# Weights of a transformer block stored tile by tile and loaded in 2 KB pieces instead of 8 and 24 KB rows

**Profile.** One profiled execution on the slowest core, in us unless ns is written; L12 is line 12 of the kernel. 1 busy time (PEld: TensorE's weight loads), 2 busy tenths in 40 slices (PEclk: granted clock), 3 DMA queues, 4 the chain that ended last, 5 costly groups with the idle time before them and its releaser, 6 DMA issues.

```text
span 676.0 us, 6783 instructions; the slowest of 8 cores (668.9 to 676.0 us)
## 1 busy us (share of the span) xinstructions
PE 586.4 (87%) x2578; PEld 451.5 (67%) x2578; DVE 531.9 (79%) x456; ACT 479.3 (71%) x456; POOL 52.8 (8%) x50
## 2 busy tenths in 40 slices
PE   5998998999998998978889787887888888787797
PEld 5986876787876767756766565665666666565474
DVE  4767777778899997997787786777877777787796
ACT  4667676587798898877677776666676666777575
POOL 2203095110100000000001000000000000000000
PEclk9999998999999997999799899989878788999889
DMA  8999999999999999899999999999999999999994
GB/s 237 336 334 345 340 329 338 343 334 300 318 296 334 346 343 336 310 314 340 341 339 344 343 343 346 343 344 346 342 349 337 342 344 347 343 344 336 332 344 160
DMA packets 20480, 222.76 MB, mean 330 GB/s; under 512 B 2400, under 2 KB 2656, under 8 KB 4064
## 3 DMA queue, kind: packets, MB, share of 16 engines
q1 hardware_dynamic: 20448, 222.33, 96.7%
HBM read 222.06 MB, written 0.26 MB: 329 GB/s over the span
## 4 chain that ended last, share of the span: by engine, by line
DMA 38%; PE 29%; DVE 15%; ACT 8%; POOL 4%; issue 4%; SPq 1%; ACTq 0%; POOLq 0%
DMA raw<-w_triples 30%; DVE w_lo L639 13%; PE bank L873 10%; DMA raw<-w 9%; PE bank L869 7%; ACT w_hi L455 6%; POOL bias L429 3%; PE bank L889 3%; PE bank L890 3%; PE bank L895 3%; PE bank L964 2%; POOL row_rs L410 1%; DVE prob L691 1%; DVE prob L706 0%; ACT sums L538 0%
## 5 line engine op out<-in xcount | busy, mean ns | idle before, releaser
L639 DVE TENSOR_TENSOR w_lo<-raw,w_hi 128x2048 fp32r<-128x2048 f32 (+1 forms) x211 | 472.7, 2266 | 115.3 <-ACT w_hi L455 113.7
L455 ACT ACTIVATE w_hi<-raw 128x2048 fp32r<-128x2048 f32 (+1 forms) x211 | 392.9, 1885 | 143.2 <-DMA raw<-w_triples 90.6
L873 PE MATMUL bank<-w_lo,h_in 128*128 128x512 f32 x352 | 108.1, 432 | 22.3 <-DVE w_lo L639 21.5
L869 PE MATMUL bank<-w_hi,h_in 128*128 128x512 f32 x352 | 109.3, 437 | 11.8 <-ACT w_hi L455 9.6
L873 PEld LDWEIGHTS bank<-w_lo,h_in 128*128 128x128 f32 x352 | 68.9, 206 | 53.5 <-DVE w_lo L639 39.6
L869 PEld LDWEIGHTS bank<-w_hi,h_in 128*128 128x128 f32 x352 | 70.9, 211 | 31.9 <-ACT w_hi L455 11.7
L964 PEld LDWEIGHTS bank<-consts,sums 128*128 128x128 f32 x352 | 48.9, 206 | 27.1 <-ACT sums L536 16.4
L964 PE MATMUL bank<-consts,sums 128*128 128x64 f32 x352 | 49.7, 288 | 17.6 <-ACT sums L536 12.5
L873 PE MATMUL bank<-w_lo,xs 128*128 128x512 f32 x192 | 54.7, 407 | 4.3 <-DVE w_lo L639 3.6
L889 PE MATMUL bank<-w_hi,xs 128*128 128x512 f32 (+1 forms) x144 | 55.8, 391 | 0.2 <-ACT w_hi L455 0.2
L869 PE MATMUL bank<-w_hi,xs 128*128 128x512 f32 x192 | 55.9, 413 | 0.0
(11 more groups left out here) (112 smaller groups left out, 448.0 us busy)
## 6 DMA issues: line engine op xcount, KB each, us to landing
raw<-w_triples SPq DMA_DIRECT2D x39, 3072.0 KB, 16.9
raw<-w SPq DMA_DIRECT2D x88, 1024.0 KB, 12.7
raw<-w SPq DMA_DIRECT2D x6, 512.0 KB, 14.9
x<-xT SPq DMA_DIRECT2D x4, 512.0 KB, 8.4
bias<-biases SPq DMA_DIRECT2D x1, 1536.0 KB, 21.4
consts<-small SPq DMA_DIRECT2D x1, 256.0 KB, 10.5
out<-outT SPq DMA_DIRECT2D x2, 128.0 KB, 8.4
consts<-small SPq DMA_DIRECT2D x1, 22.0 KB, 1.9
```

What stands on the lines that cost most here:

```text
L455: A(w_hi[:, u % HI_SLOTS, cs], raw_unit(raw, u)[:, cs], ACT.Copy).then_inc(hi_ready, 1)
L639: V.tensor_tensor(raw_unit(w_lo, u)[:, cs], raw_unit(raw, u)[:, cs], w_hi[:, u % HI_SLOTS, cs].bitcast(F32), ALU.subtract).then_inc(lo_rea ...
L869: M(bank[b.acc][:], operand(b, tile0 + q), hi[:, q * COLS:(q + 1) * COLS], start=tile0 + q == 0, stop=False)
L873: ins = M(bank[b.acc][:], operand(b, tile0 + q), lo[:, q * COLS:(q + 1) * COLS], start=False, stop=u == b.last and q == UNIT_KT - 1)
```

**Timings so far.**

| | before |
|---|---|
| median of 3 runs | 676.07 us (674.62 to 694.18) |
| the profiled execution: its time, its span | 677.94 us, 676.0 us |
| spans of the 8 cores | 668.9 to 676.0 us |
| granted TensorE clock, mean of a core | 0.944 to 0.975 |
| busy share: PE, PEld, DVE, ACT, POOL | 87%, 67%, 79%, 71%, 8% |
| DMA | 222.76 MB in 20480 packets, mean 330 GB/s |

**Computes.**

```python
xn = rms_norm(h, norm_mix_g)
q_a, k_a, v_a, q_b, k_b, v_b, g_a, g_b = split(xn @ w_in)           # 2048 -> 8448 columns
o_a = mixer_a(q_a, k_a, v_a, ...)                                   # windowed, chunked attention with a sink
o_b = mixer_b(q_b, k_b, v_b, ...)                                   # chunked attention, relative bias
merged = sigmoid(g_a) * (o_a @ w_branch_a) + sigmoid(g_b) * (o_b @ w_branch_b)
h = h + merged @ w_out
hn = rms_norm(h, norm_ffn_g)
h = h + (silu(hn @ w_ffn_gate) * (hn @ w_ffn_up)) @ w_ffn_down      # 2048 -> 5632 -> 2048
```

**Patch.** In DRAM the weights of a core become one array `w` of tiles, [units x 4, 128, 512], without padding: a tile is 256 KB in one stretch, partition after partition, and a unit is four tiles on end. A load takes its tiles with the partition outermost, so that each partition receives four pieces of 2 KB per unit (twelve for three units at once), which stand 256 KB apart in DRAM and side by side in SBUF. The bytes, the order, the number of loads, their places and the waits stay as they are. The full diff, without the host's lines on argument names:

```diff
--- before.py
+++ after.py
@@ -35,8 +35,6 @@
 HALVED = 3
 
 TRIPLES = range(81, 198)
-ROW_PAD = P * 8
-
 X_PARTS = 4
 X_KT = KT // X_PARTS
 XW = 9 * C
@@ -137,7 +135,7 @@
 PAIR_AT = tuple(range(28, 46, 3)) + tuple(range(46, 66, 2))
 
 
-def build(nc, xT, small, bias_in, w, w_triples, out):
+def build(nc, xT, small, bias_in, w, out):
     blocks, own_blocks, block_of = plan()
     ending = {b.last: b for b in blocks}
     first_of = {(b.kind, b.n): b for b in blocks}
@@ -147,7 +145,7 @@
     NPAIR = len(PAIR_AT)
     pair_at = {u: i for i, u in enumerate(PAIR_AT)}
     last_gb, last_out = first_of["gb", 3], first_of["out", 3]
-    assert NU == w.shape[0] + 3 * w_triples.shape[0] and HALVED <= SLOTS and len(TRIPLES) == 3 * w_triples.shape[0]
+    assert NU * UNIT_KT == w.shape[0] and HALVED <= SLOTS
     assert SLOTS % 3 == 0 and TRIPLES[0] % 3 == 0
 
     with ExitStack() as ctx:
@@ -293,9 +291,13 @@
             number = u + (u - (NU - HALVED))
             return [(slice(0, UNIT // 2), number), (slice(UNIT // 2, UNIT), number + 1)]
 
-        def of_own(u):
-
-            return u if u < TRIPLES[0] else u - len(TRIPLES)
+        def tiles_of(u, first, last):
+
+            return w[u * UNIT_KT + first:u * UNIT_KT + last].rearrange("q p c -> p q c")
+
+        def places(u, first, last):
+
+            return raw_unit(raw, u)[:, first * COLS:last * COLS].rearrange("p (q c) -> p q c", c=COLS)
 
         def unit_landed(u):
 
@@ -373,16 +375,17 @@
                     if u % 3 == 0:
                         sp.wait_ge(unit_used, u - SLOTS + 3)
                         place = u % SLOTS
-                        sp.dma_start(raw[:, place:place + 3, :].rearrange("p u c -> p (u c)"),
-                                     w_triples[(u - TRIPLES[0]) // 3][:, 0:3 * UNIT]).then_inc(triple_landed[place // 3], 16)
+                        sp.dma_start(raw[:, place:place + 3, :].rearrange("p u (q c) -> p (u q) c", c=COLS),
+                                     tiles_of(u, 0, 3 * UNIT_KT)).then_inc(triple_landed[place // 3], 16)
                     continue
                 if u >= SLOTS:
                     sp.wait_ge(unit_used, u - SLOTS + 1)
                 if u < NU - HALVED:
-                    sp.dma_start(raw_unit(raw, u), w[of_own(u)][:, 0:UNIT]).then_inc(landed[u % SLOTS], 16)
+                    sp.dma_start(places(u, 0, UNIT_KT), tiles_of(u, 0, UNIT_KT)).then_inc(landed[u % SLOTS], 16)
                     continue
                 for cs, n in pieces(u):
-                    sp.dma_start(raw_unit(raw, u)[:, cs], w[of_own(u)][:, cs]).then_inc(half_landed[n - (NU - HALVED)], 16)
+                    first, last = cs.start // COLS, cs.stop // COLS
+                    sp.dma_start(places(u, first, last), tiles_of(u, first, last)).then_inc(half_landed[n - (NU - HALVED)], 16)
             for n in range(OB):
                 sp.wait_ge(out_ready, n + 1)
                 sp.dma_start(out[:, groups(n), :], outT[:, groups(n), :]).then_inc(out_stored, 16)
@@ -1004,11 +1007,6 @@
     return weight.reshape(-1, P, weight.shape[1])
 
 
-def padded(rows):
-
-    return np.ascontiguousarray(np.pad(rows, ((0, 0), (0, 0), (0, ROW_PAD))))
-
-
 def stream(weights):
 
     qa, kv, qb = HEADS * C, 2 * KVH * C, HEADS * C
@@ -1051,15 +1049,12 @@
         order = np.roll(np.arange(D), -j * OUT)
         flat = stream({"in": tiled(w_in[order]), "ba": tiled(w_ba), "bb": tiled(w_bb), "out": tiled(w_out[:, order]),
                        "gate": tiled(w_gate[order]), "up": tiled(w_up[order]), "down": tiled(w_down[:, order])})
-        units = flat.reshape(P, -1, UNIT)
-        single = [u for u in range(units.shape[1]) if u not in TRIPLES]
-        triples = units[:, TRIPLES[0]:TRIPLES[-1] + 1].reshape(P, -1, 3 * UNIT).transpose(1, 0, 2)
-        streams.append((padded(units[:, single].transpose(1, 0, 2)), padded(triples), order))
+        streams.append((np.ascontiguousarray(flat.reshape(P, -1, COLS).transpose(1, 0, 2)), order))
 
     in_maps = []
     for core in range(CHUNKS * HALVES):
         c, j = core // HALVES, core % HALVES
-        body, triples, order = streams[j]
+        body, order = streams[j]
         tokens = np.concatenate([np.arange(C) + C * ((c - d) % CHUNKS) for d in range(CHUNKS)])
         xT = x[tokens].T[order].reshape(X_PARTS, X_KT, P, S).transpose(0, 2, 1, 3)
         mask = np.where(np.arange(S) // C <= c, 0.0, NEG).astype(np.float32)
...
```

More of the change, by code:

```diff
@@ L1070 @@
         in_maps.append({"xT": np.ascontiguousarray(xT.reshape(X_PARTS, P, X_KT * S)), "small": np.ascontiguousarray(small),
-                        "biases": biases, "w": body, "w_triples": triples})
+                        "biases": biases, "w": body})
     nc = bacc.Bacc("TRN2", target_bir_lowering=False, num_devices=1)
     args = [nc.dram_tensor(name, in_maps[0][name].shape, F32, kind="ExternalInput").ap()
-            for name in ("xT", "small", "biases", "w", "w_triples")]
+            for name in ("xT", "small", "biases", "w")]
     out = nc.dram_tensor("out", [P, OT, C], F32, kind="ExternalOutput").ap()
```

**Estimate beforehand.** The prediction took the weight stream (one load queue on 16 DMA engines) as the bound. It set a small piece cost against a small gapless gain and kept a small loss: 676 + 4 = 680 us, 8 times in 10 between 658 and 724 us.

**After the run.** Run time went up by 7.7%.

With the weights stored tile by tile and loaded in pieces of 2 KB the kernel takes 728.16 us (727.47 to 731.88) against 676.88 us before: 1.0773 times as long (95% interval 1.0755 to 1.0791), 51.3 us slower.

The account below looks back on a forecast made before the run.

Parts of the forecast that it names:

- The kernel is bound by its stream, and a change of the rate moves the end almost in full: From 300 to 640 us: weight loads take 3.07 us a unit; compute takes over only below about 2.5 us.
- A 2 KB piece takes about 97 ns, 1.6% over the pace: On each DMA engine: 4 KB pieces took 174 ns; with 20 ns fixed, 2 KB takes 97, against 95 to keep pace.
- The 6780 pieces per engine of the sum: Over the whole weight stream: 10 ns more on each of 6780 pieces per engine would be 68 us.
- The gapless layout might lift the rate and offset the small cost: In the load stream: data without gaps could lift the rate towards 374 GB/s; at 350 GB/s, about 661 us.
- The 4 us that were left as a small loss: On the whole time: the net loss kept after setting piece cost against gapless gain, 676 + 4 = 680 us.
- the two terms: In the load stream: 2 KB pieces 1.6% over the pace, against a gapless rate of 350 GB/s giving about 661 us.
- The strongest slower way: On each DMA engine: some 30 of 174 ns fixed, 2 KB takes 102 ns, about 720 us; slower by over 2%: 0.38.
- A longer issue hides: At the load queue: 16.9 us to landing shows another load always queued ahead, so longer issue costs nothing.

**Why the forecast missed.**

The kernel became 51.3 us slower because every piece holds a DMA engine for about 9 ns on top of the time for its bytes, and the change gives each engine 5592 pieces more (109952 packets against 20480, over 16 engines). The place of the pieces in DRAM has a small part at most: with the old padded rows kept and read in 2 KB pieces the kernel took 722.98 us, and with large rows but without padding 678.02 us. The 5 us between 722.98 and 728.16 stand in a wider spread of the cores (708.3 to 726.0 us with the tiles, 715.4 to 721.2 in the old rows); the mean span is 719.3 us in one and 718.8 in the other.

**The cost of a piece.** In the long stretch from 300 to 600 us the wall time of 16 engines divided by the data packets (those that report a load's end taken off) gives the time of a piece (the slowest core of each profiled execution):

| piece | data packets | ns per piece | line through 1 KB and 24 KB |
|---|---|---|---|
| 24 KB (before) | 4185 | 1146.9 | 1146.9 |
| 4 KB tiles | 23744 | 202.2 | 199.2 |
| 2 KB (the change) | 45045 | 106.6 | 104.5 |
| 2 KB in the old rows | 45555 | 105.4 | 104.5 |
| 1 KB tiles | 84112 | 57.1 | 57.1 |

The line is 47.4 ns per KB (346 GB/s over 16 engines) and 9.7 ns per piece. The rows between its ends lie 0.9 to 2.0% above it; the 4 KB and 1 KB kernels ran on a chip where the kernel before took 681.95 us, 0.9% more. Taken as means of all eight cores the times are 1148.4, 200.2, 104.4, 104.1 and 56.8 ns, and the line is 9.3 ns and 47.5 ns per KB: both 2 KB rows then lie within 0.2% of it and the 4 KB row 0.5% above. The whole time follows the count:

| kernel | pieces more per engine | us slower | ns per piece |
|---|---|---|---|
| the change, 2 KB | 5592 | 51.3 | 9.2 |
| old rows in 2 KB pieces | 5592 | 46.9 | 8.4 |
| tiles of 4 KB rows | 2264 | 17.5 | 7.7 |
| tiles of 1 KB rows | 12248 | 111.3 | 9.1 |
| only the singly loaded units in 2 KB pieces | 2160 | 19.1 | 8.8 |

The last row supports the count less than it seems to, as a part of its 19.1 us stands in a stretch whose 24 KB pieces were not changed, and is not explained.

With the cost of a piece known, the sum is one line: 5592 pieces x 9 ns = 50 us.

Point by point:

- *The kernel is bound by its stream, and a change of the rate moves the end almost in full.* Right for the long stretch, where 3.39 us of the stream stand against 2.68 us of TensorE, though its granted clock fell from 0.91 to 0.85 there. The start loses too, but less than by the count: on the mean of the eight cores the changed kernel issues its first load of three units at 278.3 us against 269.7, 8.6 us later, where 1944 pieces more per engine (24 for each of the first 81 units) at 9 ns would be 17.5 us.
- *A 2 KB piece takes about 97 ns, 1.6% over the pace.* This is the step that failed. It was read from 4 KB pieces in the last 9 us of loading of the kernel before, at 374 GB/s, of whose 174 ns some 20 might be fixed. So 2 KB was 20 ns fixed and 77 ns of bytes, at 426 GB/s; by the line above it is 9.7 ns fixed and 94.8 ns of bytes, and 106.6 ns were measured. The fixed part was guessed at twice its size, and the bytes 18 ns too cheap. (The 6780 pieces per engine of the sum are 6722 by the packets of the trace, which changes little.) Those 9 us were no sample of the loaded stream, because in the last four of them the neighbouring core was running out of work. DMA queues of the kernel before in the same two windows of each core's own time, 660 to 662 and 662 to 664 us, core 0 and then core 1:

```profile
DMA packets 223, 0.83 MB, mean 414 GB/s; under 512 B 21, under 2 KB 21, under 8 KB 223
...
DMA packets 232, 0.84 MB, mean 420 GB/s; under 512 B 27, under 2 KB 27, under 8 KB 232
```

```profile
DMA packets 88, 0.15 MB, mean 75 GB/s; under 512 B 14, under 2 KB 64, under 8 KB 88
...
DMA packets 1, 0.02 MB, mean 8 GB/s; under 512 B 0, under 2 KB 0, under 8 KB 0
```

  Core 0 rises to 414 to 420 GB/s as core 1 stops; from 656 to 660 us, while core 1 still loaded, it had 346 GB/s. On cores 4 and 5, which end nearly together, the same pieces show no such rise. Their queues from 658 to 661 us, core 4 and then core 5:

```profile
DMA packets 280, 1.02 MB, mean 341 GB/s; under 512 B 31, under 2 KB 31, under 8 KB 279
...
DMA packets 287, 1.05 MB, mean 350 GB/s; under 512 B 31, under 2 KB 31, under 8 KB 287
```

  While both cores of a pair load, each has about 342 GB/s, and that is the price of the bytes here.
- *The gapless layout might lift the rate and offset the small cost.* It did not. Large rows without padding ran at 340 GB/s, and 2 KB pieces took 104.1 ns in the old rows and 104.4 ns in tiles (means of eight cores). The 4 us that were left as a small loss between the two terms were not worked out from them: 1.6% of 676 us is 11 us to one side, 661 us is 15 us to the other.
- *The strongest slower way: 30 ns fixed per piece, 102 ns, about 720 us.* The right side and nearly the right size, but by luck, from the wrong split: 30 ns and 72 ns of bytes, where the line gives 9.7 and 94.8. I gave it less weight than the two small terms that were set against each other, and the range ended at 724 us, 4 us short.
- *A longer issue hides.* This holds in the case where it can be read alone: with 4 KB pieces the issues of three units took at most 368 ns on all eight cores, as against 328 before, and a loss of 7.7 ns per piece was there all the same. With 2 KB pieces some issues take several microseconds (on core 0 of the changed kernel 5102 ns at most for three units, 2774 ns at the median for one), but the 16 engines of core 1 still show a DMA share of 0.99 from 60 to 270 us and of 0.98 from 300 to 640 us.

**The piece cost is of the same order when a core loads alone.** In the changed kernel core 1 goes on loading 2 KB pieces while core 0 ends; its DMA queues at 704 to 708 and 708 to 711 us, and core 0's in the same two windows:

```profile
DMA packets 826, 1.61 MB, mean 402 GB/s; under 512 B 40, under 2 KB 40, under 8 KB 826
...
DMA packets 600, 1.16 MB, mean 386 GB/s; under 512 B 35, under 2 KB 35, under 8 KB 600
```

```profile
DMA packets 181, 0.30 MB, mean 75 GB/s; under 512 B 17, under 2 KB 65, under 8 KB 180
...
DMA packets 0, 0.00 MB, mean 0 GB/s; under 512 B 0, under 2 KB 0, under 8 KB 0
```

Alone, 2 KB take 82.9 ns (7 us x 16 over 1351 pieces) and 4 KB 157.2 ns (4 us x 16 over 407): 74.3 ns for the second 2 KB, so 8.6 ns per piece remain. These are windows of a few microseconds: taken singly they leave between 4 and 14 ns. The constant is of the size of that of the long stretch, while the bytes pass at about 440 GB/s alone and 346 with a loading neighbour. So the rate that two loading cores share does not swallow the cost of the pieces: in the long stretches, where both cores load, the two add up. Why they add up (in the engine's own handling of a piece, in the memory that serves it, or in the write to SBUF) no run here separates.

Of the shared rate, the Trainium skill's "HBM Reference", Specifications (TRN2) and the paragraph below it, says that the two cores of a pair share a bandwidth, with about 358 GB/s for each and about 425 for one that streams alone; the trace agrees in kind, with 342 and 420 GB/s. The Trainium skill's "DMA: Bandwidth & Descriptors", section Specifications, gives 512 B as the least transfer for full rate, and its section Why small descriptors are slow names a fixed overhead per packet. A fixed cost per piece is measured here as well, though no run shows that it is that overhead. The threshold does not hold in this kernel: with 4 KB pieces it is 2.7% slower, and with 1 KB pieces it takes 793.26 us (one run) against 681.95.

**What to carry to other kernels.**

In a kernel bound by its loads, count the contiguous pieces per DMA engine and multiply by the cost of a piece (about 9 ns here); add it to the byte time at the rate that the cores get while all of them load, and do not let the shared rate absorb it. Take rates for such a sum only from stretches in which the neighbouring core loads too: the last microseconds of a kernel are the wrong place. A few microseconds are also too short to show the cost itself: 4 KB pieces on cores 4 and 5 of the kernel before had 341 and 350 GB/s for 3 us, no slower than its 24 KB pieces at 342, and only over 300 us did the same size show its 325. In this kernel a row that is long within each partition was worth 51.3 us over one that follows the tiles of the products; padding or its absence mattered little (0.3%).

**What the runs showed of the hardware that was not expected.**

- The time of a piece is close to a straight line in its size from 1 KB to 24 KB, within 2% on the slowest cores and 0.5% on the mean of eight: 9.7 ns and 47.4 ns per KB with both cores of a pair loading. From two sizes and a few microseconds, it is about 8.6 ns (4 to 14) and 37 ns per KB when one core loads alone.
- The issue of a load can take microseconds. With 2 KB pieces a load of 1 MiB took SyncE 2.4 to 4.2 us to issue on core 0 between 268 and 300 us, where the median had been 0.33 us with 8 KB rows. Shortest, median and longest issue in that window, in the changed kernel:

```profile
L384 SPq DMA_DIRECT2D raw<-w x3: 2444/2707/4191, 267.1 to 273.8; - x3
```

  It may be that the queue of the 16 engines is full of pieces at that time; no run shows it. It is not the main cost here, as the 4 KB pieces lose time with issues of 368 ns.
